# Seven-slot gates, two bias loads in the projection, and 144 and 64 context dots for 128 and 80

### Which function is being tuned?

```python
proj = h @ w_in                                    # (T, 1024) @ (1024, 2560)
q, k, v, xr, yr = jnp.split(proj, [512, 1024, 1536, 2048], axis=-1)
# head group A: neighbourhood attention, with a relative-position bias
s_loc = jnp.where(col_valid, q . k_window * scale + rpb[...], NEG_INF)
s_ctx = q . k_ctx * scale
p = softmax(concat([s_loc, s_ctx]));  out = p . [v_window, v_ctx]
# head group B: per direction d
xc = conv4(xr)
r, i = sigmoid(xc @ w_a[d] + b_a[d]), sigmoid(xc @ w_i[d] + b_i[d])
log_a = 8 * r * log_sigmoid(lam[d])
h = scan(exp(log_a), sqrt(-expm1(2 * log_a)) * (i * xc), h0[d])
y = (h_f + h_b) * gelu(yr)
# later, per token and chosen expert e (here the 256 context tokens, 128 experts each)
act = gelu(x . u[e]);  out = sum_e g[e] * act * v[e]
```

### Which lines change?

The gates and scans of a latent tile go over seven slots instead of eight, the first tile's begin with slot 6 instead of 8, and ScalarE follows the same table of turns. A latent tile of VectorE has 8 dots a direction, not 10. Two of the four bias pairs are loaded, padded and added to the band inside the projection. The constants split the 256 dots 144, 64 and 48.

```diff
+EARLY_BIAS = 2
+def load_bias(io, sp, bias, q, landed):
+    for half in range(2):
+        sp.dma_start(bias[half * 64:half * 64 + 64, 2 * q:2 * q + 2, half:half + 15, :],
+                     io["rel_bias"][:, 2 * q:2 * q + 2, :, :]).then_inc(landed, 16)
+def add_band(nc, keep, bias, q):
+    pair = bias[:, 2 * q:2 * q + 2, :, :]
+    return nc.vector.tensor_tensor(pair, pair, keep["band"][:, :].unsqueeze(1).unsqueeze(1)
+                                   .broadcast_to([P, 2, ROW_OFFSETS, GRID_W]), ALU.add)
...
+    FIRST_SLOT, TILE_SLOTS = (SLOTS_PER_SLAB, SLOTS_PER_SLAB) if front is None else (2 * FRONT_TILES + 2, SLOTS_PER_SLAB - 1)
+    def tile_at(turn):
+        ct, step = divmod(turn - FIRST_SLOT, TILE_SLOTS)
+        return (ct, step) if 0 <= ct < RG_TILES else (None, None)
...
+            if not context:                                        # SyncE
+                sp.wait_ge(tile_done, RG_TILES)
+                for q in range(EARLY_BIAS):
+                    load_bias(io, sp, bias_tiles(fused), q, early.bias_in[q])
...
-                    if a:                                          # TensorE, slabs 0 to 3
-                        gate_products(a - 1, slot)
+                    gate_products(*tile_at(SLOTS_PER_SLAB * a + slot))
...
-                gate_products(RG_TILES - 1, slot)                  # TensorE, the v slab
+                gate_products(*tile_at(SLOTS_PER_SLAB * SLABS + slot))
...
-            for slot in range(0 if front is None else 2 * FRONT_TILES, SLOTS_PER_SLAB):
-                copy_features(0, slot)                             # ScalarE
-            for ct in range(RG_TILES - 1):
-                tile(ct, copy_features)
-            tile(RG_TILES - 1, copy_v)
+            for turn in range(0 if front is None else 2 * FRONT_TILES, SLOTS_PER_SLAB * (SLABS + 1)):
+                a, slot = divmod(turn, SLOTS_PER_SLAB)
+                ct, step = tile_at(turn)
+                gate_step(ct, step)
+                if a < SLABS:
+                    copy_features(a, slot)
+                else:
+                    copy_v(a, slot)
+                if step == TILE_SLOTS - 1:
+                    gelu(ct)
...
-                    dots(2)                                        # VectorE, each direction of a tile
+                    dots(2 if context else 1)
...
-                    dots(3)
+                    dots(3 if context else 2)
...
+            if not context:                                        # VectorE, after the last tile
+                bias = bias_tiles(fused)
+                for half in range(2):
+                    nc.vector.memset(bias[half * 64:half * 64 + 64, 0:2 * EARLY_BIAS, 15 - 15 * half, :], NEG)\
+                      .then_inc(bias_padded, 1)
             dots(len(dots_left))
+            if not context:
+                dve.wait_ge(bias_padded, 2)
+                for q in range(EARLY_BIAS):
+                    dve.wait_ge(early.bias_in[q], 32)
+                    add_band(nc, keep, bias, q)
...
-                for q in range(PAIRS):                             # attention, SyncE
-                    for half in range(2):
-                        sp.dma_start(bias[...], io["rel_bias"][...]).then_inc(bias_in[q], 16)
-                    if q == 0:
-                        sp.dma_start(v_ctx[:, :, :], ...).then_inc(v_in, 16)
+                sp.dma_start(v_ctx[:, :, :], ...).then_inc(v_in, 16)
+                for q in range(EARLY_BIAS, PAIRS):
+                    load_bias(io, sp, bias, q, bias_in[q])
...
-                dve.wait_ge(bias_ready, generation)                # attention, VectorE
-                if n == 0:
+                if i >= EARLY_BIAS:
+                    dve.wait_ge(bias_ready, generation)
+                if n == 0 and j >= EARLY_BIAS:
                     dve.wait_ge(bias_in[j], 32)
...
-PROJECTION_DOTS, ATTENTION_DOTS = 128, 80
+PROJECTION_DOTS, ATTENTION_DOTS = 144, 64
```

More of the change, by code:

```diff
@@ L528, in __init__ @@
         self.k_in = signals.sem(f"{name}_k_in")
+        self.bias_in = [signals.sem(f"{name}_bias_in{q}") for q in range(EARLY_BIAS)] if k_ctx is not None else []
     def hold(self, scope):
@@ L542, in loaded, with bias_tiles @@
         return self.slab_in[a % self.count][n], 16 * (a // self.count) + 16
+def bias_tiles(fused):
+    return fused[:, 0:9, :].rearrange("p a t -> p (a t)")[:, 0:HEADS * ROW_OFFSETS * GRID_W]\
+        .rearrange("p (h j c) -> p h j c", h=HEADS, j=ROW_OFFSETS)
+def load_bias(io, sp, bias, q, landed):
[6 more added lines that the diff above has]
+                                   .broadcast_to([P, 2, ROW_OFFSETS, GRID_W]), ALU.add)
 def load_half(io, sp, early, a, n):
@@ L598, in projection_and_rg_lru @@
         own = s.sem("own_vector")
+        bias_padded = s.sem("bias_padded")
         if context:
@@ L778, in copy_v @@
                       .then_inc(v_taken, 1)
[L780 to L819, removed]
@@ new lines, in _, with sigmoids @@
+            c = Chain(act, own_act)
+            def sigmoids(ct, slot):
+                for n in GATES_IN_SLOT[slot]:
+                    which, (at, width) = n // C, CH[n % C]
+                    d, out, row = which // 2, (r, i_gate)[which % 2], (RG["bias_a"], RG["bias_i"])[which % 2] + which // 2
+                    if n == C and ct:
+                        act.wait_ge(scanned, 2 * ct)
+                    if n == 2 * C:
+                        act.wait_ge(ratio_ready, 2 * ct + 1)
+                    if n == 3 * C:
+                        act.wait_ge(scanned, 2 * ct + 1)
+                    act.wait_ge(product, PRODUCTS * ct + n + 1)
+                    c.link(nc.scalar.activation(out[:, at:at + width], gate_ps[n % 2][:, 0:width], ACT.Sigmoid,
+                                                bias=cols[:, row, ct:ct + 1]))
+                    act.sem_inc(gates_ready, 1)
@@ new lines, in decays, with root @@
+            def decays(ct, d):
+                decay, decay_neg = RG["decay"] + d, RG["decay_neg"] + d
+                if ct == 0 and d == 0:
+                    act.wait_ge(decay_ready, 1)
+                nc.scalar.activation(a_t[:, :], r[:, :], ACT.Exp, scale=cols[:, decay, ct:ct + 1])
+                nc.scalar.activation(q_t[:, :], r[:, :], ACT.Tanh, scale=cols[:, decay_neg, ct:ct + 1])\
+                  .then_inc(decays_ready, 1)
+            def root(ct, d):
+                act.wait_ge(ratio_ready, 2 * ct + d + 1)
+                nc.scalar.activation(q_t[:, :], q_t[:, :], ACT.Sqrt).then_inc(root_ready, 1)
@@ L820, in tile, with gelu @@
+            def gelu(ct):
                 act.wait_ge(taken, 4 + ct + 1 + 2)
@@ L823, in tile, with gate_step @@
                 c.reset()
+            def gate_step(ct, step):
+                if step in (0, 1):
+                    sigmoids(ct, step)
+                if step == 2:
+                    decays(ct, 0)
+                if step == 3:
+                    root(ct, 0)
+                    sigmoids(ct, step)
+                if step == 4:
+                    sigmoids(ct, step)
+                if step == 5:
+                    decays(ct, 1)
+                if step == 6:
+                    root(ct, 1)
             act.wait_ge(decay_asked, 1)
             nc.scalar.activation(work[:, 1, :, :], work[:, 0, :, :], ACT.Exp, scale=-1.0).then_inc(e_ready, 1)
-            for slot in range(0 if front is None else 2 * FRONT_TILES, SLOTS_PER_SLAB):
-                copy_features(0, slot)
-            for ct in range(RG_TILES - 1):
-                tile(ct, copy_features)
-            tile(RG_TILES - 1, copy_v)
+            for turn in range(0 if front is None else 2 * FRONT_TILES, SLOTS_PER_SLAB * (SLABS + 1)):
[8 more added lines that the diff above has]
+                    gelu(ct)
         @block.vector
@@ L975, in attention @@
         if not context:
-            bias = fused[:, 0:9, :].rearrange("p a t -> p (a t)")[:, 0:HEADS * ROW_OFFSETS * GRID_W]\
-                .rearrange("p (h j c) -> p h j c", h=HEADS, j=ROW_OFFSETS)
+            bias = bias_tiles(fused)
             k_ctx = early.k_ctx
@@ L1017, in _ @@
             def _(sp):
-                for q in range(PAIRS):
-                    for half in range(2):
-                        sp.dma_start(bias[half * 64:half * 64 + 64, 2 * q:2 * q + 2, half:half + 15, :],
-                                     io["rel_bias"][:, 2 * q:2 * q + 2, :, :]).then_inc(bias_in[q], 16)
-                    if q == 0:
-                        sp.dma_start(v_ctx[:, :, :], io["v_ctx"].rearrange("l p n -> p l n")).then_inc(v_in, 16)
+                sp.dma_start(v_ctx[:, :, :], io["v_ctx"].rearrange("l p n -> p l n")).then_inc(v_in, 16)
+                for q in range(EARLY_BIAS, PAIRS):
+                    load_bias(io, sp, bias, q, bias_in[q])
             @block.gpsimd
@@ L1028, in _ @@
                 for half in range(2):
-                    c.step(nc.gpsimd.memset(bias[half * 64:half * 64 + 64, :, 15 - 15 * half, :], NEG))
```

(7 more changed lines are left out.)

### What did one profiled run look like?

The page is one execution under the profiler, slowest core; times in us unless marked ns, Lnnn a source line. Parts: engine busy times, 40 slices in busy tenths (PEclk is TensorE's granted clock), DMA queues, the critical chain, the costliest instruction groups (busy, mean ns, idle before and its releaser), DMA issues. The chain is left out here.

```text
span 3515.2 us, 46526 instructions
## 1 busy us (share of the span) xinstructions
PE 3113.6 (89%) x15031; PEld 2047.1 (58%) x15031; DVE 2672.8 (76%) x5957; ACT 1045.9 (30%) x1888; POOL 1920.4 (55%) x1678
## 2 busy tenths in 40 slices
PE   6879999598989996776899999999999999999894
PEld 4646446466454443565565667766666667666663
DVE  2329788797677998798897777877777778777777
ACT  4631234365111110686112222222222222222222
POOL 0000567454335566452786777766666666766672
PEclk9989999799999998899899999999999999999997
DMA  9432787676857888699999999999999999999996
GB/s 338 153 127 73 255 276 265 202 238 214 324 218 262 298 296 323 233 396 367 406 388 360 397 397 412 405 400 383 376 377 381 378 375 406 410 410 370 357 401 247
DMA packets 374870, 1133.21 MB, mean 322 GB/s; under 512 B 33032, under 2 KB 99848, under 8 KB 374592
## 3 DMA queue, kind: packets, MB, share of 16 engines
q0 software_dynamic: 221184, 805.40, 61.0%
q1 hardware_dynamic: 145040, 318.50, 24.3%
q10 hardware_dynamic: 8496, 7.44, 0.7%
HBM read 1077.51 MB, written 53.71 MB: 322 GB/s over the span
## 5 line engine op out<-in xcount | busy, mean ns | idle before, releaser
L404 POOL DMA_INDIRECT ahead_row<-in_u_rows,keep_tables x256 | 339.2, 1325 | 652.2 <-POOLq L102 361.7
L2582 POOL DMA_INDIRECT exp_value_row<-in_v_rows,exp_v_id x448 | 580.8, 1296 | 155.6 <-issue 132.2
L2571 POOL DMA_INDIRECT edge_row<-in_u_rows,edge_id_and_dot x416 | 460.7, 1108 | 313.8 <-issue 140.1
L2435 PE MATMUL exp_a_ps<-exp_xT_hi,exp_u_hi 128*128 128x512 f32 x1024 | 410.8, 401 | 17.2 <-DVE exp_u_lo L2599 9.0
L2435 PE MATMUL exp_a_ps<-exp_xT_hi,exp_u_lo 128*128 128x512 f32 x1024 | 401.0, 392 | 1.3 <-issue 1.3
L2435 PE MATMUL exp_a_ps<-exp_xT_lo,exp_u_hi 128*128 128x512 f32 x1024 | 401.4, 392 | 0.6 <-issue 0.5
L2635 DVE CUSTOM_DVE_ANT_0 edge_row<-edge_row,keep_tables 128x1024 f32<-128x1024 f32 x256 | 313.1, 1223 | 107.8 <-DMA edge_row<-in_u_rows,edge_id_and_dot 96.5
L2714 DVE TENSOR_TENSOR keep_acc<-exp_o_ps,keep_acc 128x1024 f32<-128x1024 f32 x256 | 311.3, 1219 | 87.1 <-PE exp_o_ps L2463 55.4
L414 DVE CUSTOM_DVE_ANT_0 ahead_row<-ahead_row,ahead_x 128x1024 f32<-128x1024 f32 x256 | 305.2, 1218 | 81.2 <-DMA ahead_row<-in_u_rows,keep_tables 80.3
L2463 PE MATMUL exp_o_ps<-exp_v_hi,exp_w_hi 128*128 128x512 f32 x896 | 295.9, 412 | 67.0 <-DVE keep_acc L2714 61.6
L2463 PE MATMUL exp_o_ps<-exp_v_hi,exp_w_lo 128*128 128x512 f32 x896 | 289.0, 404 | 0.0
(11 more groups left out here) (425 smaller groups left out, 5806.5 us busy)
## 6 DMA issues: line engine op xcount, KB each, us to landing
edge_u_raw<-in_uT SPq DMA_DIRECT2D x128, 512.0 KB
exp_v_raw<-in_v_rows SPq DMA_DIRECT2D x112, 512.0 KB
exp_g_raw<-scratch_g SPq DMA_DIRECT2D x64, 512.0 KB
scratch_g<-place_grid SPq DMA_DIRECT2D x3, 8192.0 KB
proj_ctx_mod_slab<-in_w_mod SPq DMA_DIRECT2D x8, 2048.0 KB, 13.7
heads_early_room<-in_w_in SPq DMA_DIRECT2D x10, 1024.0 KB, 10.9
mod_slab<-in_w_mod SPq DMA_DIRECT2D x4, 2048.0 KB, 20.1
queries_slab<-in_w_q SPq DMA_DIRECT2D x4, 2048.0 KB, 27.3
```

Of the source, the lines that this page charges most:

```text
L404: nc.gpsimd.indirect_dma_start(out=ahead.row[:, n % KEY_RING, :], out_offset=None, in_=io["u_rows"], in_offset=bass.IndirectOffsetOnAxis(a ...
L2435: mm = nc.tensor.matmul(a_ps[e][:, :], u[part][:, e, k, :], xT[xp][:, k, :], start=(k == 0 and part == 0 and xp == 0), stop=(k == KD - 1 a ...
L2571: nc.gpsimd.indirect_dma_start(out=row, out_offset=None, in_=io["u_rows"] if mode != "last" else io["v_rows"].rearrange("a b n -> (a b) n" ...
L2582: nc.gpsimd.indirect_dma_start(out=value_row[:, 4 * (j % 2) + t, :], out_offset=None, in_=io["v_rows"].rearrange("a b n -> (a b) n"), in_o ...
```

### How fast was the old version?

| what | us |
|---|---|
| median of 3 runs | 3503.65 |
| lowest, highest | 3499.32, 3526.28 |
| profiled execution, its own time | 3516.97 |
| its span | 3515.2 |
| PE busy | 3113.6 (89%) |
| DVE (VectorE) busy | 2672.8 (76%) |
| POOL (GpSimd) busy | 1920.4 (55%) |
| ACT (ScalarE) busy | 1045.9 (30%) |

### Did it help?

New time over old: 1.0074, so slower.

| | before | changed |
|---|---|---|
| median, us | 3511.13 (14 runs) | 3535.07 (14 runs) |
| lowest to highest, us | 3492.51 to 3526.28 | 3522.9 to 3553.81 |
| ratio, 95% interval | | 1.0074 (1.0053 to 1.0096) |
| profiled execution: its time, its span | 3516.97, 3515.2 | 3523.01, 3521.2 |

The changed kernel is slower by 0.74%, some 26 us by the ratio (the two medians are 24 us apart). Here is the end of its projection, the part that answers to the earlier trace rows: the timeline of VectorE (start, duration, instruction, idle before and its releaser).

The account below looks back on a forecast made before the run. The prediction took VectorE to set the projection's end, with a closing burst of dots paced by gathered rows. 25 to 36 us later less 15 to 18 back gave net about 17 us: 3520 us, range 3494 to 3543.

Parts of the forecast that it names:

- VectorE and not TensorE ends the projection: End of the projection: VectorE closes the stage at 650.4 us, some 16 us after TensorE.
- The last tile's final multiply at about 609 us, with 36 dots then left: Last projection tile on VectorE: final multiply moves from 636.9 to about 609 us, leaving 36 dots instead of 4.
- The burst: 37 dots at 1.9 us, 70 us: After the last tile's final multiply: 37 dots 1.9 us apart take 70 us; a 1.6 us pace was the milder case.
- near 687: Projection's end after burst, two band adds (4.6 us) and copy: near 687 us, about 36 us later.
- The attention gives back 11 us for the bias: Attention's first two steps: bias waits of 5.01 and 1.86 us and two 2.29 us band adds vanish, 11 us.
- Sixteen fewer dots in the attention give 4 to 7 us: Attention: 18 us come off VectorE, but with TensorE busy 77.8 of 80 us late only 4 to 7 count.
- The strongest way to the other side: Projection's idle time for rows absorbs the added dots; stage ends near 650, attention's 15 us remain, about 3489 us.
- 25 to 36 us of loss: Projection's end: 25 us later at a burst pace of 1.6 us, about 36 us later at 1.9 us.
- 15 to 18 us of gain: Attention: 11 us from the bias plus 4 to 7 us from sixteen fewer dots, 15 to 18 us back.

### Why the kernel is slower, and why the prediction was nearly right

**The main cause is where the 16 added context dots run.** The change raises the dots of the latent projection from 128 to 144 and lowers those inside a tile from 28 to 24. All that doesn't fit in the tiles, 36 dots, is done after the last tile, in one go, beside TensorE's last 32 us of projections and then in 54.5 us in which TensorE waits for it. There a dot costs its share of a buffer's turn and not its own time: with the ring of four row buffers the dots started 1.86 us apart. With eight buffers for these 36 dots and nothing else changed they started 1.24 us apart, the projection was 19.9 us shorter, and the kernel came to a ratio of 1.0019 (0.9992 to 1.0046) to the kernel before. Changing only the two numbers in the kernel before made it 0.67% slower (0.39 to 0.94%), with 30.7 us more in the projection and 1.5 us less in the attention. Putting only the two numbers back in the changed kernel brought it to a ratio of 1.0009 (0.998 to 1.0038).

**The other two parts nearly cancel.** Shifting the gates to seven slots, with four dots fewer in each tile, brought the last tile's final multiply from 636.9 to 612.2 us. It changed the projection's length by 1.1 us only, by the kernels that differ in the gates alone (324.8 us without, 325.9 us with, both with 144 dots and no early bias): what the gates gave, the dots taken out of the tiles used up behind them; no run parts these two. The early bias made the projection 15.2 us longer and the attention 14.3 us shorter. Step by step from the kernel before to the changed one, the added dots, the gates and the early bias made the projection 30.7, 1.1 and 15.2 us longer, and the attention 1.5 us shorter, 1.5 us longer and 14.3 us shorter. The sum is 32.7 us for the two stages together (529.1 us less 496.4 us).

The moved gates have a cost that is hidden here. From the stage's first gathered row to the end of the last projection product TensorE took 277.4 us before and 286.6 us after, and the two kernels that differ in the gates alone show the same (277.8 and 286.9 us). TensorE now waits 4.5 us for ScalarE before a group of the first tile's gate products and 1.3 us later on, and the four products behind the first wait took 3.78 us instead of 1.88 us, at a granted clock of 0.66 from 410 to 420 us. As VectorE ends the stage, this costs nothing yet.

Point by point:

- *VectorE and not TensorE ends the projection.* Right. TensorE had been idle for 16.7 us at the stage's end before, and for 54.5 us after the change.
- *The last tile's final multiply at about 609 us, with 36 dots then left.* Right: 612.2 us, in a run whose stage began 2.3 us later.
- *The burst: 37 dots at 1.9 us, 70 us.* The mechanism and the pace were right (1.86 us where nothing disturbed it), and the size was not: 38 dots took 79 us, from 613.5 to 693.0 us. The step that failed is that the prediction took the pace of the kernel before for a stretch in which the change itself puts four bias loads of 480 KB beside the gathers. They landed 8.3 to 18.0 us after their issue, and four dots took 17.3 us where they took 9.8 us with the loads away. The stage's copy ended at 699.7 us, not near 687 as forecast. The prediction's own terms add up to 686, and of the 14 us that were missing the burst has 8, the later final multiply 3, and 2.5 are the multiply's and the last dot's own time, which the sum left out. The Trainium skill's page "DMA: Bandwidth & Descriptors", section "Queues, rings and completion order", says that each DMA engine goes round the queues that have work, one packet at a time; by that rule the loads take turns with the gathers. The trace fits this: from 616 to 640 us the gathers' queue took 58.7% of the DMA engines' time and the loads' queue 31.6%, and from 618 to 636 us five gathers were issued instead of the ten with the loads away.
- *The attention gives back 11 us for the bias.* Somewhat more: 14.3 us. The waits and adds on VectorE were counted, not what the engines behind it waited: in the first 80 us of the attention TensorE waited 25.0 us for ScalarE's scores with the bias loads there, and 13.5 us without.
- *Sixteen fewer dots in the attention give 4 to 7 us.* Too much: 1.6 and 1.5 us in the two pairs of kernels that differ by them alone. Of the 18 us taken off VectorE nine tenths fell where another engine set the pace: TensorE was busy 77.8 of 80 us late in the stage, and that row spoke for almost nothing.
- *The strongest way to the other side: the projection's idle time absorbs the dots.* It didn't: the 16 dots alone made the projection 30.7 us longer. VectorE's idle time lay between rows of the same ring, and dots added at the stage's end brought more of it.

The prediction had 25 to 36 us of loss and 15 to 18 us of gain, which allows 7 to 21 us, and took 17 us. The two stages lost 32.7 us by the traces, and the kernel 26 us by the ratio. The predicted 3520 us was 15 us below the measured 3535.07 us, and the range up to 3543 us held it. Seven of those 15 us are the kernel before, whose median was 3503.65 us in three runs and 3511.13 us in fourteen. So the cause was right and the size half of what the stages show; that the attention's 14.3 us nearly met the predicted 15 to 18 us is luck, as the bias gave more, the dots gave less, and the gates, which were put at nothing there, took 1.5 us.

The traces' 33 us and the measured 26 us differ by what follows the attention. From the first product of the routing with a value row out of the ring's buffers (1071.7 us before, 1105.5 us after) to the end of the span the six profiled kernels took 2415.7 to 2443.5 us, at a DMA share of 0.96 to 0.97. The changed kernel had the shortest of these and the two kernels with the gates in their old place the longest (2443.5 and 2442.6 us), but the profiled execution of the changed kernel was also nearly its fastest one (3523.01 us, median 3535.07). Whether the change gives back a few us there stays open.

### What carries over to other kernels?

Work that fills an engine's gaps is cheap only where another engine sets the pace; the same work left over at the end of a stage is paid in full, at the pace of its supply (here 1.9 us a dot, where its own time is 1.2 us). So before moving filler from one stage to another, count how many pieces still fit between the pieces of real work in the new stage, and cost the remainder at the spacing of a burst, not at an instruction's duration. If consumer and producer of a ring wait for each other in the same stretch while the DMA engines are not full, try more buffers, from tiles that are dead by then. Loads that are moved into such a stretch can slow the supply that it hangs on. And ask what a move does to the engine that does not end the stage: here TensorE lost 9 us, which the stage's length does not show.

### What did the runs show of the hardware beyond what was expected?

- With eight row buffers the gathers took 0.94 us each and every dot followed at 1.24 us, at 384 GB/s over 42 us; with four, the gathers took 1.17 us in the mean and the same chain ran at 263 GB/s. The Trainium skill's page "DMA: Bandwidth & Descriptors", section "Anatomy of one DMA — SWDGE (gpsimd) path", gives a transfer from GpSimd about 2.0 us and its bytes over 436 GB/s; for a 512 KB row that would be an estimated 3.2 us. Here it took longer, and the measurement decides: with four buffers, and with the bias loads landed (from 637.6 us on), the dots that waited for their row started 5.1 to 6.7 us after the start of its gather, GpSimd's own 0.9 to 1.8 us included. Another 1.5 to 2.4 us passed from a dot's start to the next gather into its buffer, which makes up the 7.4 us in which a buffer came round.
- TensorE's longer idle time did not bring its clock back later. After 54.5 us of idle time its granted clock was 0.50 of full speed (the 1.2 GHz level) for the first 10 us and back at 1.00 (2.4 GHz) in the stretch from 729 us, 30 us into the attention; before, after 16.7 us of idle time, it took from 650 to 690 us, with the waits for the bias in between. The busy time by stretch of the kernel before, and then of the changed one:

```profile
650.00:660.00 10.00, 2.93 (x8) 1.26 (x8) 1.91 (x7) 1.28 (x1) 4.79 (x6) 0.50 0.67 169
...
680.00:690.00 10.00, 7.34 (x61) 4.76 (x61) 9.05 (x20) 4.26 (x10) 3.55 (x3) 0.83 0.40 121
690.00:700.00 10.00, 7.07 (x78) 5.07 (x74) 9.31 (x23) 6.29 (x16) 2.71 (x3) 1.00 0.56 179
```

```profile
699.00:709.00 10.00, 6.36 (x20) 3.34 (x22) 3.04 (x10) 4.10 (x7) 4.37 (x6) 0.50 0.70 194
709.00:719.00 10.00, 7.45 (x60) 4.84 (x56) 7.39 (x18) 4.61 (x11) 2.62 (x2) 0.86 1.03 268
719.00:729.00 10.00, 6.59 (x48) 4.04 (x48) 7.78 (x19) 3.86 (x9) 2.61 (x2) 0.83 0.60 209
729.00:739.00 10.00, 8.45 (x72) 5.60 (x72) 8.61 (x27) 6.73 (x16) 4.81 (x4) 1.00 0.36 110
```
